# A decoder block in one launch: the order of the early units, the small columns and the second norm

### Which function is being tuned?

```python
mod = silu(c) @ w_ada + b_ada          # 6 vectors of 2048: shift1, scale1, gate1, shift2, scale2, gate2
h = rms_norm(x, g_norm1) * (1 + scale1) + shift1
gq, gk, gv, gg, ga_low, fq, fk, fv, f_logit, gate_a, gate_b = split(h @ w_in)
log_a = log_sigmoid(ga_low @ w_gla_a_up + b_gla_a) / 16
o_a = rms_norm(gla_chunked(gq / 16, gk, gv, log_a), g_gla_out) * silu(gg)       # 4 heads, chunks of 64
o_b = forgetting_attention(fq, fk, fv, log_sigmoid(f_logit + b_fox_f))          # 16 heads of 128
x += gate1 * ((sigmoid(gate_a) * (o_a @ w_proj_gla) + sigmoid(gate_b) * (o_b @ w_proj_fox)) @ w_out)
h2 = rms_norm(x, g_norm2) * (1 + scale2) + shift2
x += gate2 * (relu(h2 @ w_ff1) ** 2 @ w_ff2)                                    # d_ff = 8192
out = rms_norm(x, g_final)
```

### What does the change do?

`LOAD_AT` spreads the loads of units 3 to 34 evenly over the pieces. The first two units run at piece 16, before the matmul of piece 17; units from 12 on are split only from piece 32 on. VectorE makes the first chunk of h before it takes piece 16, the first of the second group. The second piece of work on shift1 runs two k-tiles per piece over four pieces. The small columns wait for unit 32 and later and are issued two pairs per unit. The rides of `gb` stand 6 units apart instead of 3, `gbh` has another place, and the first turned section `fq` is turned one unit later. In the first feed-forward section `norm2_apply` comes ahead of the split of the same step, and the squaring, turning and splitting of `up` 0 come one step later.

```diff
-LOAD_AT = [15, 15, 15] + [17 + 7 * _i // 4 for _i in range(9)] + [32] + [33 + 4 * _i // 3 for _i in range(22)]
-SHIFT_P = 55
+LOAD_AT = [15, 15, 15] + [17 + 10 * _i // 7 for _i in range(32)]
+SHIFT_P = 56
-    for _r in range(max(_p + 2, KT), PIECES):
+    for _r in range(max(_p + 2, KT if _g < 12 else 2 * KT), PIECES):
         SPLIT[_r] = _g + 1
     if _g < G_FOX + FOX_EARLY:
-        for _r in range(max(LOAD_AT[_g | 1] + 3, KT + 1), PIECES):
+        for _r in range(KT if _g < 2 else LOAD_AT[_g | 1] + 3, PIECES):
             RUN[_r] = _g + 1
-SHIFT_GB = [G_GLA + 14 + 3 * n for n in range(UG)]
+SHIFT_GB = [G_GLA + 14 + 6 * n for n in range(UG)]
-    gbh = at("gbh", [P, TT, NB], r1 + 12288)
+    gbh = at("gbh", [P, TT, NB], r1 + 28672)
...
             for j in range(UG):
-                pool.wait_ge(s_pe, G_FOX - 3 + j)
+                pool.wait_ge(s_pe, G_FOX + j // 2)
...
-                    if u in (12, 20, 28, 36):
+                    if u in (20, 28, 36) or u == (12 if it else 13):
                         ff_hi(4 * it + u // 8 - 1)
...
             for p in range(PIECES):
+                if p == P_0[1]:
+                    lo(split)
+                    split = norm1_chunk(0, split + 1)
                 ada_first(p)
...
-                if p == P_0[1]:
-                    lo(split)
-                    split = norm1_chunk(0, split + 1)
...
-                if SHIFT_P <= p < SHIFT_P + 8:
-                    shift_lo(p - SHIFT_P)
+                if SHIFT_P <= p < SHIFT_P + 4:
+                    for kt in (2 * (p - SHIFT_P), 2 * (p - SHIFT_P) + 1):
+                        shift_lo(kt)
...
             def gla_split(h, t):
                 dve.wait_ge(s_gt, h * 2 + (t + 1))
-                if h == 1:
+                if h == 3:
                     dve.wait_ge(s_wadd, 4)
...
                     g = G_FF + 64 * it + u
+                    if it == 0:
+                        norm2_early(u)
                     for n in ahead(g):
                         lo(n)
                     mod(g)
                     if it == 0 and u < 12:
-                        norm2(u)
+                        norm2_late(u)
-                    if u in (8, 16, 24, 32):
+                    if u in (16, 24, 32) or u == (8 if it else 9):
                         ff_sq(4 * it + u // 8 - 1)
-                    if u in (12, 20, 28, 36):
+                    if u in (20, 28, 36) or u == (12 if it else 13):
                         ff_lo(4 * it + u // 8 - 1)
...
-                    if it == 0 and u == 7:
+                    if it == 0 and u == 8:
                         turn(("fq", 0), fqk_tok)
...
-                    if u in (11, 19, 27, 35):
+                    if u in (19, 27, 35) or u == (11 if it else 12):
                         turn(("up", 4 * it + u // 8 - 1), t5)
```

More of the change, by code:

```diff
@@ L1636, in norm2_lo, with norm2_early, norm2_late @@
                                        hT[:, k, 0, :].bitcast(F32), ALU.add, ALU.subtract).then_inc(s_hl, 1)
-            def norm2(u):
+            def norm2_early(u):
+                if u == 3:
+                    dve.wait_ge(s_rrow, 1)
+                if 3 <= u < 11:
+                    for k in (2 * (u - 3), 2 * (u - 3) + 1):
+                        norm2_apply(k)
+            def norm2_late(u):
                 if u == 0:
@@ L1647, in norm2 @@
                         x2_lo(k)
[L1648 to L1652, removed]
                 if 4 <= u < 12:
```

### What does the profiler show before the change?

One profiled execution on the slowest core, in us unless ns is written; L12 is line 12 of the kernel. 1 busy time (PEld: TensorE's weight loads), 2 busy tenths in 40 slices (PEclk: granted clock), 3 DMA queues, 4 the chain that ended last, 5 costly groups with the idle time before them and its releaser, 6 DMA issues.

```text
span 1872.7 us, 21852 instructions
## 1 busy us (share of the span) xinstructions
PE 1825.5 (97%) x8355; PEld 1480.9 (79%) x8355; DVE 1261.2 (67%) x1420; ACT 852.3 (46%) x1090; POOL 30.4 (2%) x60
## 2 busy tenths in 40 slices
PE   6998999999999999999999999999999999999998
PEld 2676788888887888888887888788888888888886
DVE  5987776676777768667666787876555555555555
ACT  4444454544544554334433455443444344434443
POOL 1003100000000000000000000000000000000000
PEclk9999999999999999999999999999999999999999
DMA  9999799799998897999999886687666666666663
GB/s 380 359 362 258 215 227 273 239 239 252 234 240 264 242 219 245 253 263 315 309 248 260 270 295 215 216 278 234 194 183 182 198 190 187 188 196 189 185 191 124
DMA packets 215505, 449.91 MB, mean 240 GB/s; under 512 B 14821, under 2 KB 31557, under 8 KB 215018
## 3 DMA queue, kind: packets, MB, share of 16 engines
q1 hardware_dynamic: 213496, 444.70, 79.8%
q10 hardware_dynamic: 1138, 3.50, 0.5%
q0 software_dynamic: 768, 0.31, 0.2%
HBM read 446.31 MB, written 2.10 MB: 239 GB/s over the span
## 4 chain that ended last, share of the span: by engine, by line
PE 83%; DMA 8%; DVE 5%; issue 2%; ACT 2%; SPq 0%; POOL 0%; ACTq 0%; POOLq 0%; DVEq 0%
PE ps L1858 77%; DMA raw<-in_w_in 4%; DMA first<-in_w_ada 3%; DVE wlo L1216 2%; PE ps L1842 1%; ACT whi L730 1%; DMA raw<-in_w_proj_fox 1%; DVE acch L1188 1%; PE ps L1962 1%; DVE acc L1347 0%; PE ps L1768 0%; PE ps L1766 0%; PE ps L2014 0%; PE ps L1816 0%; PE ps L1826 0%
## 5 line engine op out<-in xcount | busy, mean ns | idle before, releaser
L1216 DVE TENSOR_TENSOR wlo<-raw,whi 128x1024 fp32r<-128x1024 f32 x604 | 738.6, 1224 | 540.8 <-ACT whi L730 538.2
L730 ACT ACTIVATE whi<-raw 128x1024 fp32r<-128x1024 f32 x604 | 638.9, 1059 | 931.4 <-PE ps L1858 650.6
L1858 PE MATMUL ps<-whi,hT 128*128 128x512 f32 x3264 | 1041.5, 395 | 10.1 <-DVE wlo L1216 9.6
L1858 PEld LDWEIGHTS ps<-whi,hT 128*128 128x128 f32 x3264 | 614.7, 188 | 156.6 <-DVE wlo L1216 17.1
L1858 PE MATMUL ps<-wlo,hT 128*128 128x512 f32 x1632 | 636.7, 390 | 0.0
L1858 PE MATMUL ps<-whi,oaT 128*128 128x512 f32 x1248 | 390.7, 391 | 0.0
L1858 PEld LDWEIGHTS ps<-wlo,hT 128*128 128x128 f32 x1632 | 307.6, 188 | 63.5 <-issue 2.2
L1858 PEld LDWEIGHTS ps<-whi,oaT 128*128 128x128 f32 x1248 | 234.3, 188 | 49.5 <-issue 1.2
L1858 PE MATMUL ps<-wlo,oaT 128*128 128x512 f32 x624 | 242.9, 389 | 0.0
L1347 DVE SCALAR_TENSOR_TENSOR acc<-raw,cond,acc 128x1024 f32<-128x1024 f32 x120 | 153.4, 1278 | 0.4 <-issue 0.3
L1858 PEld LDWEIGHTS ps<-wlo,oaT 128*128 128x128 f32 x624 | 117.2, 188 | 25.2 <-issue 1.2
(11 more groups left out here) (255 smaller groups left out, 837.0 us busy)
## 6 DMA issues: line engine op xcount, KB each, us to landing
raw<-in_w_ff SPq DMA_DIRECT2D x264, 512.0 KB, 4.1
raw<-in_w_in SPq DMA_DIRECT2D x256, 512.0 KB, 6.9
raw<-in_w_ada SPq DMA_DIRECT2D x128, 512.0 KB, 5.8
first<-in_w_ada SPq DMA_DIRECT2D x64, 512.0 KB, 10.5
raw<-in_w_in SPq DMA_DIRECT2D x64, 256.0 KB, 5.9
raw<-in_w_proj_fox SPq DMA_DIRECT2D x32, 512.0 KB, 6.0
raw<-in_w_proj_gla SPq DMA_DIRECT2D x32, 512.0 KB, 5.7
raw<-in_w_out SPq DMA_DIRECT2D x32, 512.0 KB, 5.3
```

The costliest lines, as they stand in the source:

```text
L730: nc.scalar.activation(parts(g)[0][:], raw[POS_G[g] % RING][:], ACT.Copy).then_inc(s_hi, 1)
L1216: V.tensor_tensor(rest[:], raw[POS_G[g] % RING][:], top[:].bitcast(F32), ALU.subtract).then_inc(s_lo, 1)
L1858: i = T.matmul(ps[bank(name, t)][:], src[:, kt, hl, tk], w[:, k, :], start=(kt == 0 and n == 0), stop=(kt == KT - 1 and n == 2))
```

### How long did it take before?

| what | value |
|---|---|
| time, median of 3 runs | 1877.19 us (1873.36 to 1877.25) |
| the profiled execution | 1874.45 us, span 1872.7 us |
| TensorE busy | 1825.5 us (97%), 8355 matmuls |
| VectorE busy | 1261.2 us (67%) |
| ScalarE busy | 852.3 us (46%) |
| read from HBM | 446.31 MB, 239 GB/s over the span |
| chain that ended last | PE 83%, DMA 8%, DVE 5% |

### What happened to the run time?

Change in run time: -0.81%.

The changed kernel took 1860.08 us (median of 5, 1858.20 to 1861.28). The kernel before, run beside it, now had 1873.63 us (median of 5, 1873.36 to 1877.25). The ratio is 0.9919, 95% interval 0.9904 to 0.9933: 15.2 us faster. Three of the five runs of the kernel before are those of the table ahead of the change. Predicted were 1868.0 us, 1862.5 to 1873.5.

The account below looks back on a forecast made before the run. TensorE, busy 97% of the span, sets the time; only gaps and lower-clock stretches can be won. 3.5 + 3 + 4.3 + 1 = 11.8 us, less 3, leaves about 9 of 1877.2: 1868.0 us, range 1862.5 to 1873.5.

Parts of the forecast that it names:

- the start: First units and h's first chunk ahead of waits for w_ada pieces: the first unit starts about 3.5 us earlier.
- fq's turn: Turning fq one unit later removes its 2.67 us wait for ScalarE's copy, partly into a weight wait: 2 us.
- the first feed-forward turn: Turning the first feed-forward section one unit later removes its 2.34 us wait for VectorE: 2.3 us.
- rides of gb: Spread gate-shift transfers: no gain counted; named only as a danger, that later rides find no slack.
- the lower clock: Slower TensorE stretches behind the waits of the two turns: about 1 us won.
- small columns moved and loads made even: Early stream: 16 transfers of 64-byte pieces moved behind unit 32, even load sequence included: 3 us.
- given back: Earlier start partly lost to the transfers that bound the stretch up to 155 us: 3 us taken off.
- The way to the other side: Bunched small transfers starve loads after unit 32, later rides find no slack: 1881 us; slower given 0.03.

Follow-up runs that it names:

- early part: Kernel before with only even loads, first units and h's first chunk ahead, small columns behind unit 32, fq turned one unit later: 1868.17 us, ratio 0.9985.

### Why was the prediction wrong?

The direction was right, and three of its steps named stalls that did go: the start, fq's turn and the first feed-forward turn. The time, 1860.1 us, lay below its range (1862.5 to 1873.5). The main cause of the measured outcome is that three separate groups of TensorE stalls went at once, each worth roughly 4 us: by the ratios the kernel gained 15.2 us (0.9919; the medians 1873.63 and 1860.08 us differ by 13.6), and 13.7 us when measured again (0.9927). With one of the three put back it was slower than the whole by 4.9 us (rides of gb), 4.7 us (second norm) and 4.7 us (early part), from ratios of 0.9953, 0.9952 and 0.9952 against 0.9927. In the traces, where each part is seen in its own stretch, they are worth 3.8, 4.3 and 3.6 us, the first to about 2 and the last to about 2.5 us.

**The rides of gb were left out of the sum. This is the step that failed.** The prediction named them only as a danger and gave their spreading nothing. Alone it gave 2.6 us (ratio 0.9986, 0.9973 to 0.9999), within the whole 4.9 us. A ride is a transfer of 512 KB that takes a slot of the same ring of five as the weights and 1.5 us of VectorE. At 3 units apart, between the pieces of `w_ada` that also ride, there are up to 12 rides in 17 units; the spread kernel has at most 9. The chain of the kernel before shows a stretch in GLA head 1 with such a crowd (start, length, what):

```profile
582.82 6.70 DMA raw<-in_w_in
...
589.55 1.07 ACT whi L730
...
590.64 1.23 DVE wlo L1216
591.86 0.35 DVE am L1478
...
592.71 1.13 PE ps L2025 x2
```

ScalarE and VectorE stand in order behind a transfer; the masked scores come late, and TensorE waits for them. Before:

```profile
592.71 1.13 PE L2025 MATMUL ps<-gv,am 128*128 128x512 f32 x2 [2.85 <-DVE am L1478]
```

```profile
590.00:600.00 10.00, 7.29 (x19) 4.24 (x20) 7.56 (x9) 5.20 (x11) 0.00 (x0) 0.83 0.95 288
```

The changed kernel waits less at that place, and its clock stays at 1.00:

```profile
586.62 1.12 PE L2031 MATMUL ps<-gv,am 128*128 128x512 f32 x2 [1.47 <-DVE am L1479]
```

This wait is not the work of the rides alone. Over ten traces it is 1.05 to 1.95 us in the five kernels with spread rides and 1.57 to 3.75 us in the five without, and the lower clock follows it in three of the latter, behind 2.85, 3.33 and 3.75 us. With the rides alone put back into the whole it was 1.57 us, the clock stayed at 1.00, and the loss was in the waits for split weights: 9.1 us against 5.5 us, with the span 3.8 us longer. Most of the gain falls between the first turns of GLA heads 0 and 1, at 557 and 612 us in the kernel before: the lead grows there by 2.9 to 5.1 us in the five kernels with spread rides and by -1.8 to 2.3 us in the others.

**The second norm was sized too small.** The prediction took 2.3 us for the wait and about 1 us for the lower clock behind this turn and fq's together, half of it for this one. The clock was 0.87 in 1170 to 1180 us and 0.95 in the next 10 us, which by itself is 1.3 + 0.5 us. The measured worth is 4.3 us, the same in the traces of all five kernels that have the part. The Trainium skill, "TensorE: Matmul & The Clock Gate", section "What's actually happening", says that the engine's clock follows how busy it has recently been and stands at half rate after idling. The trace agrees here: the turn took 1.72 us behind the wait of 2.34 us, and 1.04 us in the changed kernel, which has no wait. It is not certain each time: in one of the ten traces the wait of 2.35 us was there and the clock stayed at 1.00 behind it.

**The early part was probably sized too large.** It was counted at 3.5 us (start) + 3 (small columns moved and loads made even) + 2 (fq's turn) + half of 1 (clock) - 3 (given back), 6 us. Measured: 2.8 us alone (ratio 0.9985, 0.9968 to 1.0003), 4.7 us within the whole, 3.6 us by the traces; the first interval just reaches 6. The start was right, unit 0 came 4.8 us earlier, and so was the warning: by 114 us the lead was 0.1 us. Transfers ran at 379 GB/s or more in both kernels between 100 and 130 us, and TensorE, ahead of them, waited 2.26 us at 71.65 us for the sums over a group of `w_ada`. The doubtful term is the 3 us. With the small columns alone issued as before, the early part took 1869.03 us against 1868.17, while the ratios (0.9978 and 0.9985) point the other way. So the full 3 us are not seen for the small columns, and what the even loads give was not run by itself. The reading behind the term was off as well: it took the rate as 380 GB/s until 155 us and the fall as the small columns' doing. The rate was 309 GB/s already in 130 to 140 us, before the first small transfer at 140.63 us, when packets under 2 KB went from 119 to 950 in 10 us. With the small transfers it fell further, to 161 GB/s before the change and to 182 GB/s after it. The Trainium skill, "DMA: Bandwidth & Descriptors", section "Specifications", says that pieces below 512 bytes do not run at line rate. The trace agrees for the 64-byte pieces: in 150 to 160 us their queue moved 0.11 MB in 14.2% of the engines' time, the large loads 1.99 MB in 72.0%. Moving them behind unit 32 moves that cost and does not remove it.

Part of the early gain was also lost again further on. At the first decay logits (202 us before) the five kernels with the whole early part are 6.6 us ahead on average and the four without it 1.3 us; at the forget turn 12 us later it is 4.0 and 0.5 us. Between the two the clock fell in all five of the former and in one of the latter.

**The level it started from was high.** The prediction subtracted 9.2 us (its terms add up to 8.8) from 1877.2 us, a median of three runs. Later medians of the same kernel were 1873.63 (5 runs), 1871.13 (31) and 1875.44 us (16), its runs ranging from 1865.1 to 1880.0 us. So the miss of 7.9 us has two parts: 3.6 us of level, and 4.3 us by which the medians differ more than the 9.2 us forecast (4.5 to 6.0 us by the ratios). From 1873.63 us the same forecast would have been 1864.4 us and its range, 5.5 us to either side, would have held 1860.1 us; the terms would have been as wrong. The profiled run, at 1874.45 us, was a warning that stood on the page.

**The way to the other side did not come.** The small transfers, now bunched, did not starve the loads behind unit 32 for more than 1.4 and 1.0 us of waiting, and the later rides did find slack: the waits for split weights and masked scores behind 550 us were 3.8 us together against 7.4 us before.

### What carries over to other kernels?

Where one engine is busy 97% of the span, list all its stalls with the clock behind each, and ask of every hunk, also of one that reads like housekeeping (a stride in a schedule, a buffer moved to allow it), which stall of the list it touches. A short stall costs its length plus the slow stretch behind it: here 2.3 us of waiting were worth 4.3 us. A start won ahead of a stretch that transfers bound is not kept: 4.8 us at unit 0 were 0.1 us at 114 us. And one trace of a kernel can lie some us off the next of the same program, so read a small part from several traces, stretch by stretch.

### What did the runs show of the hardware?

The clock also fell without an idle gap in the records. In the changed kernel TensorE shows no gap around 200 us, yet the clock granted was 0.83 and then 0.60 of full, which means that it stood at the lower of its two levels (1.2 and 2.4 GHz) for part of these windows, during and after eight matmuls with 17 rows. Windows of 6 us: length, then busy time and number of instructions of TensorE, its weight loads, VectorE, ScalarE and GpSimd, then granted clock, DMA share, GB/s:

```profile
188.00:194.00 6.00, 6.00 (x31) 4.77 (x30) 4.11 (x8) 1.06 (x1) 0.86 (x3) 1.00 0.94 315
194.00:200.00 6.00, 6.00 (x15) 2.49 (x14) 4.34 (x5) 3.62 (x7) 0.00 (x0) 0.83 0.68 204
200.00:206.00 6.00, 6.00 (x17) 4.56 (x17) 2.10 (x3) 3.06 (x3) 0.00 (x0) 0.60 0.46 146
```

The eight matmuls took 4.83 us there and 3.69 us in the kernel before:

```profile
195.50 4.83 PE L1916 MATMUL ps<-wup,gl 17*128 17x512 f32 x8
```

```profile
202.39 3.69 PE L1910 MATMUL ps<-wup,gl 17*128 17x512 f32 x8
```

This took 3.2 us of a lead of 6.9 us. The kernel with the norm alone, whose early part is that of before, has the same fall (4.60 us), so it can come without the early part; but all five kernels with the whole early part have it, and of the other five only that one and the one with the small columns issued as before. What decides it was not found.

Such falls are one cause by which traces of the same code differ: of the four kernels with the early part of before, the one with the fall went from 1.5 us ahead at the decay logits to 1.7 us behind at the forget turn, and the other three kept their leads. They are not the only one: the changed kernel reached the forget turn 3.7 us and, traced again, 5.1 us ahead, with the fall in both traces; there 1.4 us lay between them at the sums of the third group already.
